# Three resident experts instead of two, and streamed experts taken in pairs of turns

### Which function is being tuned?

```python
scores = softmax(h @ w_router)                        # 576 tokens (512 + 64), D = 1024, 16 experts
sel = scores + b_router
best_group = argmax(sum of the top 2 of each group of 4 experts)
idx = top_k(sel within best_group, 2)                 # two experts for each token
w_sel = scores[idx] / sum(scores[idx])
act = silu(h @ w_gate[e]) * (h @ w_up[e])             # w_gate, w_up: 1024 x 512 f32, 2 MB each
y = sum over the two e of w_sel * (act @ w_down[e])   # w_down: 512 x 1024 f32, 2 MB
x = layer_norm(alpha * x + g_f * y)
```

### Which lines change?

Three experts are residents now, one after the other in buffer A: the one with most tokens in four parts, the next in two, the third in one, at the very end. Thirteen experts are streamed. Experts 0, 1 and 6 of the order have blocks of their own; 2 and 3, 4 and 5, 7 and 8, 9 and 10, 11 and 12 are pairs. In a turn of a pair TensorE takes one tile of each of the two experts (up, up, down, down); a pair has as many turns as the larger of the two has tiles. TensorE waits for gate and up weights in each `up`. After a pair the queue asks for gate and up of the two experts that follow, each as soon as the last up matmuls from that buffer are through, and then for both down weights. The adaLN weights of the next layer and the rows for the second LayerNorm go to other slots, and the table and the arithmetic that fills it change with the order of blocks.

```diff
-STREAMED = EXPERTS - 2
+RESIDENTS = 3
+STREAMED = EXPERTS - RESIDENTS
-PARTS = 3
-BLOCKS = [kind for g in range(2 * PARTS) for kind in (("s", 2 * g), ("s", 2 * g + 1), ("r", g))] + [("s", 12), ("s", 13)]
+BLOCKS = [("s", 0), ("s", 1), ("r", 0), ("p", 2), ("r", 0), ("p", 4), ("r", 0), ("s", 6), ("r", 0), ("p", 7), ("r", 1), ("p", 9),
+          ("r", 1), ("p", 11), ("r", 2)]
+WIDTH = [1 if kind == "s" else 2 for kind, _ in BLOCKS]
+BLOCK_PLACE = [n if kind == "s" else n + 1 if kind == "p" else EXPERTS - 1 - n for kind, n in BLOCKS]
+SHARE = [8 if kind != "r" else (1, 2, 4)[n] for kind, n in BLOCKS]
+EXTRA = [0, 0, 7, 0, 5, 0, 3, 0, 1, 0, 6, 0, 2, 0, 4]
...
-             [0, 1, 3, 4, 6, 3, 8, 2, 6, 3, 8, 2]]
+             [3, 4, 0, 1, 2, 3, 8, 6, 2, 3, 8, 6]]
...
@@ SyncE
-                for r in range(2):
...
-                        load_expert(BUF_A, bass.ds(res, 1), tiles_to("r", PARTS - 1))
-                    for n in range(2 if r == 0 else 8, 8 if r == 0 else STREAMED):
-                        load_expert((BUF_B, BUF_C)[n % 2], bass.ds(e, 1), tiles_to("s", n - 2))
...
+                for k, (kind, n) in enumerate(BLOCKS):
+                    if kind == "s" and n + 2 < STREAMED:
+                        load_expert((BUF_B, BUF_C)[n % 2], expert_of(SEATS.index(n + 2)), base + end_of_table(sp, k) + 1)
+                    if kind == "p" and n + 2 < STREAMED:
+                        passed = base + end_of_table(sp, k)
+                        after = [m for m in range(2) if n + m + 2 < STREAMED]
+                        experts = [expert_of(SEATS.index(n + m + 2)) for m in after]
+                        for m in after:
+                            buffer = (BUF_B, BUF_C)[(n + m) % 2]
+                            sp.wait_ge(up_mm, passed + m)
+                            load_k(buffer[0], up_rows("w_gate", experts[m]))
+                            load_k(buffer[1], up_rows("w_up", experts[m]))
+                        for m in after:
+                            sp.wait_ge(y_mm, passed + m)
+                            load_f((BUF_B, BUF_C)[(n + m) % 2][2], experts[m])
+                    if kind == "r" and n + 1 < RESIDENTS and ("r", n) not in BLOCKS[k + 1:]:
+                        load_expert(BUF_A, expert_of(len(SEATS) - RESIDENTS + n + 1), base + end_of_table(sp, k) + 1)
...
-                block_passed("r", 2 * PARTS - 1)
+                block_passed(13)
...
                     load_ada(l + 1, 0)
                     load_ada(l + 1, 1)
-                    block_passed("s", STREAMED - 2)
+                    block_passed(14)
@@ TensorE
-                base = pe.value_load(table[0:1, T_BASE:T_BASE + 1], min_val=0, max_val=DEPTH * MAX_TILES)
+                ends = [end_of_table(pe, k) for k in range(-1, N_BLOCKS)]
+                found = [(turns_of_table(pe, k), ends[k]) for k in range(N_BLOCKS)]
...
+                    pe.wait_ge(landed[buffer[0]], LANDED * fills[buffer[0]])
+                    pe.wait_ge(landed[buffer[1]], LANDED * fills[buffer[1]])
...
                         else:
-                            up(buffer, 0, start + g * 2, True)
-                            up(buffer, 1, start + g * 2 + 1, False)
-                            down(buffer, 0, start + g * 2, True)
-                            down(buffer, 1, start + g * 2 + 1, False)
+                            up(used[0], 0, start + g * 2, True)
+                            up(used[-1], 1, start + g * 2 + 1, False)
+                            down(used[0], 0, start + g * 2, True)
+                            down(used[-1], 1, start + g * 2 + 1, False)
```

More of the change, by code:

```diff
@@ L146, in build @@
         ln_b_bc = reg_h[:, 3 * D:4 * D]
-        gate2_bc = slot(2)[:, 0:2 * D].rearrange("p (s c) -> p s c", s=2)
-        ln2_g_bc = slot(2)[:, 2 * D:3 * D]
-        ln2_b_bc = slot(2)[:, 3 * D:4 * D]
+        gate2_bc = slot(6)[:, 0:2 * D].rearrange("p (s c) -> p s c", s=2)
+        ln2_g_bc = slot(6)[:, 2 * D:3 * D]
+        ln2_b_bc = slot(6)[:, 3 * D:4 * D]
         route_t = [reg_h[:, 4096:4608].rearrange("p (k t) -> p k t", k=4),
@@ new lines, in build @@
+        turns_b, tiles_b, end_b, start_b, ones_b = (reg_m[:, o + 50 + n * N_BLOCKS:o + 50 + (n + 1) * N_BLOCKS] for n in range(5))
+        res_vals = reg_m[:, o + 126:o + 138].rearrange("p (v r) -> p v r", r=2)
+        keys_e = reg_m[:, o + 138:o + 170].rearrange("p (n e) -> p n e", n=2)
+        res_wide = reg_m[:, o + 202:o + 394].rearrange("p (v r e) -> p v r e", v=6, r=2)
+        res_by_e = reg_m[:, o + 394:o + 506].rearrange("p (v e) -> p v e", v=7)
+        past = reg_m[:, o + 506:o + 746].rearrange("p (n t e) -> p n t e", n=3, t=TILES)
@@ L389, in block_of_table, with turns_of_table, end_of_table, after_all @@
         def block_of_table(eng, k):
[L390 to L395, removed]
+            return turns_of_table(eng, k), end_of_table(eng, k - 1)
+        def turns_of_table(eng, k):
+            most = NTOK // TILE if k < FIXED else NTOK // (2 * TILE)
+            return eng.value_load(table[0:1, T_COUNT + k:T_COUNT + k + 1], min_val=1, max_val=most)
+        def end_of_table(eng, k):
+            if k < 0:
+                return 0
+            return eng.value_load(table[0:1, T_END + k:T_END + k + 1], min_val=sum(WIDTH[:k + 1]), max_val=MAX_TILES)
+        def after_all(eng, base, tiles):
+            return base + tiles
         def turns_after(eng, turns, n_tiles):
@@ L453, in _ @@
                     numbers = a["plan"].rearrange("a c -> (a c)")
-                    for to, first, last in ((0, 0, EXPERTS), (EXPERTS + FIXED, EXPERTS + FIXED, 48 + STREAMED), (66, 48 + STREAMED, 129)):
+                    for to, first, last in ((0, 0, EXPERTS), (EXPERTS + FIXED, EXPERTS + FIXED, 2 * EXPERTS), (PLAN, 51 + STREAMED, 51 + STREAMED + TM)):
                         sp.dma_start(plan[:, to:to + last - first], numbers[first:last].partition_broadcast(P)).then_inc(setup_in, LANDED)
@@ L541, in _, with expert_of @@
-                block_passed("r", 2 * PARTS - 1)
+                def expert_of(seat):
+                    at = T_EXPERT + seat
+                    return bass.ds(sp.value_load(table[0:1, at:at + 1], min_val=0, max_val=EXPERTS - 1), 1)
+                sp.wait_ge(mixout_mm, TILES * (l + 1))
+                res = expert_of(len(SEATS) - RESIDENTS)
+                load_k(BUF_A[0], up_rows("w_gate", res))
+                load_k(BUF_A[1], up_rows("w_up", res))
+                load_f(BUF_A[2], res)
@@ new lines, in block_passed @@
+                def block_passed(k):
+                    sp.wait_ge(y_mm, base + end_of_table(sp, k) + 1)
+                for k, (kind, n) in enumerate(BLOCKS):
[15 more added lines that the diff above has]
+                        load_expert(BUF_A, expert_of(len(SEATS) - RESIDENTS + n + 1), base + end_of_table(sp, k) + 1)
+                    if k == 2 and l + 1 < DEPTH:
+                        load_b_ada(l + 1)
+                        load_small(sp, l + 1)
@@ L652, in _, with gather @@
                 pool.wait_ge(table_ready, l + 1)
-                tiles = pool.value_load(table[0:1, T_TILES:T_TILES + 1], min_val=EXPERTS, max_val=MAX_TILES)
-                base = pool.value_load(table[0:1, T_BASE:T_BASE + 1], min_val=0, max_val=DEPTH * MAX_TILES)
                 h_quarters = h_dram.rearrange("t (q c) -> (t q) c", q=4)
-                def gather(c, turn, at):
-                    i, buffers = base + at, landing_of[c]
+                def gather(c, turn, i, at):
+                    buffers = landing_of[c]
                     n, first = len(buffers), buffers[0]
@@ L675, in _ @@
                         following = block_of_table(pool, k + 1)
-                    c = kind_of(k)
+                    one, other = f"s{n % 2}", f"s{1 - n % 2}"
                     with pool.Fori(0, n_tiles) as g:
-                        gather(c, turns[c] + g, start + g * len(landing_of[c]))
-                    turns[c] = turns_after(pool, turns[c], n_tiles)
+                        if kind == "s":
+                            gather(one, turns[one] + g, base + start + g, start + g)
+                        elif kind == "p":
+                            gather(one, turns[one] + g, base + start + g * 2, start + g)
+                            gather(other, turns[other] + g, base + start + g * 2 + 1, start + n_tiles + g)
+                        else:
+                            gather("r", turns["r"] + g, base + start + g * 2, start + g * 2)
+                    for c in {"s": (one,), "p": (one, other), "r": ("r",)}[kind]:
+                        turns[c] = turns_after(pool, turns[c], n_tiles)
+                tiles = end_of_table(pool, N_BLOCKS - 1)
                 pool.wait_ge(y_out, LANDED * (base + tiles + 1))
@@ L693, in _ @@
                 pick_rows(4)
+                base = after_all(pool, base, tiles)
             for n, s in ((2 * DEPTH, new_conv_out), (2 * DEPTH, k_out[0]), (3 * DEPTH, k_out[1]), (TILES * DEPTH, v_out)):
```

(87 more changed lines are left out.)

187 lines of the change are left out of this document (82 added, 105 removed).

### What did one profiled run look like?

How to read it: one execution, slowest core, us unless ns; L and a number is a source line. 1 busy time by engine, 2 the same in 40 slices (tenths; PEclk the granted TensorE clock), 3 DMA queues, 4 the chain that set the end, 5 groups by cost and what they waited for, 6 DMA issues and landing times.

```text
span 1554.0 us, 31538 instructions
## 1 busy us (share of the span) xinstructions
PE 1248.3 (80%) x12223; PEld 689.3 (44%) x12223; DVE 710.4 (46%) x1475; ACT 372.1 (24%) x977; POOL 161.8 (10%) x254
## 2 busy tenths in 40 slices
PE   3799988879459998996779999787954998867854
PEld 1454544434235755553244455343432555534531
DVE  1389625657722222221649973464773222211118
ACT  0200145510113323323020012562010333221220
POOL 0000000000011221120200000000001221101120
PEclk9899998879679999998889999896976999999987
DMA  9976220151488899989685622006146899999332
GB/s 330 337 286 230 78 85 14 33 194 41 183 316 321 309 372 403 387 312 358 225 325 217 216 93 78 14 14 220 41 182 260 307 363 349 407 410 406 129 104 99
DMA packets 114632, 351.52 MB, mean 226 GB/s; under 512 B 9342, under 2 KB 9640, under 8 KB 114526
## 3 DMA queue, kind: packets, MB, share of 16 engines
q1 hardware_dynamic: 95694, 290.79, 49.1%
q0 software_dynamic: 14272, 46.85, 8.5%
q10 hardware_dynamic: 4560, 12.46, 2.3%
HBM read 320.80 MB, written 29.28 MB: 225 GB/s over the span
## 4 chain that ended last, share of the span: by engine, by line
PE 53%; DVE 19%; DMA 13%; ACT 5%; issue 4%; SPq 3%; DVEq 1%; ACTq 1%; POOLq 0%; POOL 0%
PE pair L1705 15%; PE pair L1486 11%; PE pair L1646 7%; PE pair L1717 6%; DVE reg_m L1031 3%; DVE ring L1031 3%; PE pair L1473 2%; ACT reg_m L879 2%; DMA reg_m<-h_scratch,slot_now 2%; DMA reg_w<-in_w_up 2%; DMA ring<-in_w_up 2%; DMA y_scratch<-reg_m 2%; DMA ring<-in_w_gate 1%; DMA ring<-in_w_down 1%; PE pair L1589 1%
## 5 line engine op out<-in xcount | busy, mean ns | idle before, releaser
L1705 PE MATMUL pair<-ring,reg_m 128*32 128x256 f32 x4672 | 266.0, 383 | 27.7 <-DVE reg_m L1336 25.2
L1705 PEld LDWEIGHTS pair<-ring,reg_m 128*32 128x32 f32 x4672 | 159.0, 111 | 130.7 <-issue 46.4
L1343 DVE TENSOR_TENSOR reg_m<-reg_m,pair 128x128 f32<-128x128 f32 x95 | 27.3, 287 | 377.7 <-ACT reg_m L871 375.0
L879 ACT ACTIVATE reg_m<-pair 32x256 f32<-32x256 f32 x380 | 142.9, 376 | 180.4 <-PE pair L1717 126.3
L1486 PE MATMUL pair<-ring,reg_w 128*128 128x512 f32 x384 | 179.6, 616 | 5.7 <-DVE ring L999 5.7
L1717 PE MATMUL pair<-ring,reg_m 128*32 128x256 f32 x2336 | 136.0, 379 | 22.5 <-DVE reg_m L1347 22.5
L1473 PE MATMUL pair<-reg_w,ring 128*128 128x512 f32 x256 | 118.2, 616 | 7.7 <-DMA ring<-in_w_in 4.8
L1646 PE MATMUL pair<-ring,reg_m 128*128 128x512 f32 x256 | 115.4, 613 | 0.0
L1486 PEld LDWEIGHTS pair<-ring,reg_w 128*128 128x128 f32 x384 | 72.3, 196 | 94.9 <-issue 93.2
L1717 PEld LDWEIGHTS pair<-ring,reg_m 128*32 128x32 f32 x2336 | 82.3, 110 | 69.9 <-issue 29.3
L1336 DVE STREAM_TRANSPOSE reg_m<-reg_m 128x256 f32<-128x256 f32 x95 | 58.3, 636 | 100.5 <-issue 61.1
(11 more groups left out here) (302 smaller groups left out, 1334.3 us busy)
## 6 DMA issues: line engine op xcount, KB each, us to landing
ring<-in_w_gate SPq DMA_DIRECT2D x18, 2048.0 KB, 8.5
ring<-in_w_up SPq DMA_DIRECT2D x18, 2048.0 KB, 12.8
ring<-in_w_down SPq DMA_DIRECT2D x18, 2048.0 KB, 11.4
reg_w<-in_w_gate SPq DMA_DIRECT2D x14, 2048.0 KB
reg_w<-in_w_up SPq DMA_DIRECT2D x14, 2048.0 KB, 12.0
reg_w<-in_w_down SPq DMA_DIRECT2D x14, 2048.0 KB, 12.3
ring<-in_w_ada SPq DMA_DIRECT2D x12, 2048.0 KB, 12.9
ring<-in_w_in SPq DMA_DIRECT2D x10, 2048.0 KB, 10.3
```

What stands on the lines that cost most here:

```text
L879: ins = A(y_row[b][:, q * Q:(q + 1) * Q], bank(2 + b)[q * TILE:(q + 1) * TILE, 0:Q], ACT.Copy)
L1343: V.tensor_tensor(act_row[b], silu_g[b], bank(b)[:, P:2 * P], ALU.mult).then_inc(act_done, 1)
L1705: ins = mm(bank(b)[q * TILE:(q + 1) * TILE, 0:2 * P].rearrange("p (s c) -> p s c", s=2), tok_t[b][:, k, :], both[:, :, c:c + P], start=(k ...
```

### What were the times without the change?

| what | us |
|---|---|
| median of three runs | 1560.01 |
| the profiled execution, its own time | 1555.7 |
| its span in the trace | 1554.0 |
| TensorE busy with matmuls | 1248.3 (80%) |
| VectorE busy | 710.4 (46%) |
| first up matmul of the experts in layer 0; last down matmuls start | 445.70; 724.80 (+ 1.93) |
| the same in layer 1 | 1188.66; 1497.06 (+ 1.93) |
| mean DMA rate over the span | 226 GB/s |

### Did it help?

Faster: a run takes 1.7% less time than it did.

The changed kernel took 1531.43 us, the median of four runs (1528.96 to 1532.73), against 1557.16 us for the kernel before in the same comparison. The ratio is 0.9831, with a 95% interval of 0.9801 to 0.9862: 26 us faster, 1.7%. The profiled execution has a span of 1529.1 us (1554.0 before).

The account below looks back on a forecast made before the run. TensorE was taken to bound layer 0's experts; in layer 1 TensorE, then the weight stream, then TensorE again. The terms gave 1560 - 14 - 36 + 2 = 1512 us, range 1494 to 1534.

Parts of the forecast that it names:

- The sum: Whole kernel: 1560 us, less 14 in layer 0, less 36 in layer 1, plus 2 for adaLN weights, giving 1512 us.
- Layer 0, 14 us less: Experts of layer 0: pair savings less the costs of the third resident and of waits for weights, net about 14 us less.
- 20 for the pairs: Layer 0: five pairs of streamed experts save 20 us of TensorE.
- 4 for the third resident: Layer 0: the third resident, one tile in a turn of two, costs 4 us.
- two waits: Layer 0: second and third residents' weights, asked for one pair (10.4 us) ahead, cost some 2 us of waiting each time.
- the 4.1 forecast: Pair turn: two tiles take 10.4 us instead of 14.5, so each pair saves about 4.1 us of TensorE.
- Layer 1, 36 us less: Experts of layer 1: walking through the blocks gives 274 us instead of 310, thus 36 us less.
- These two terms: Layer 1: last weights in some 12 us earlier; largest formerly streamed expert, as a resident in four turns, 11 us less.
- TensorE's own pair savings hide behind the stream: Layer 1: TensorE's pair and turn savings stay hidden until the last weights are in, about 237 us after the start.
- the early refill of gate slots: Weight queue, layer 1: freed gate slots refilled before the pair's down is done, so the queue hardly rests; some 12 us earlier.
- The next layer's adaLN weights: Between layers: these weights now queue behind the third resident, 2 us more.
- The way to slower: Layer 1: two-turn resident parts (21 us) make pairs wait some 15 us; with layer 0 likewise, 1575 us; slower 0.03.

### Why was the prediction right about the direction and 19 us too low?

In what follows a resident is an expert whose weights stay in one buffer while its tiles are worked off in several parts. The streamed experts pass through the other two buffers in turn. A pair turn takes one tile of each of two streamed experts, both up parts before both down parts, where the kernel before took them one after the other.

The kernel became 26 us faster because the experts of layer 1 take 274.2 us instead of 310.3, and those of layer 0 275.7 instead of 281.0. Against it stand 18 us in the two layers together for 30 table reads on TensorE ahead of the first tile.

Read block by block from the two traces of layer 1, the streamed experts 2 to 12 take 84.2 us instead of 114.3. Only 4.4 of these 30.1 us are shorter waits for weights (11.7 us instead of 16.1). The other 25.7 us are won in the turns themselves, 4.3 for each of six pair turns. The third largest expert takes 41.6 us instead of 52.8, and all the other blocks together take 5.2 us more.

Edits of the changed kernel show that each part is needed. With the two experts of every pair taken one after the other, layer 1 is 16.9 us longer; with the eight tiles of the third largest expert taken one at a time, 13.1 us. With the first resident's eight turns as 3, 3, 1, 1 instead of 2, 2, 2, 2, it is 15.6 us longer, because TensorE then waits 25.7 us for weights. Together that is more than 36 us, so these costs overlap.

Point by point:

- **The sum left out the table reads; this is the step that failed.** It had a term for layer 0, one for layer 1 and one for the next layer's weights, and took for granted that the experts start when their tokens are there. The kernels' code shows the cause: TensorE used to read three entries ahead of its first block and the rest inside single turns, where it waits for an activation anyway, and now it reads 30 first. At 0.64 us each that is 19.13 us of idle time where there had been 10.16, ended by the gather of tokens. With twelve of the reads moved to where TensorE waits for VectorE, the kernel took 1515.87 us, and 28 unused reads put into the kernel before made it 21 us slower.
- **The whole sum: 48 us less was forecast, 26 came.** In the traces the reads cost 18.2 us, layer 0 gained 8.6 us less than forecast, the stretch between the layers 4.2 us more, and layer 1 what was forecast. That the kernel with twelve reads moved lies only 4 us from the forecast 1512 us is luck: the misses that are left in it have opposite signs, and the forecast started from 1560 us for a kernel before that measured 1557.16 us beside the changed one.
- **Layer 0, 14 us less was forecast, 5.4 came.** The forecast's own terms give 12 and not 14: 20 for the pairs, less 4 for the third resident, less 2 each for two waits. From the start of each block to the start of the next, the five pairs take 56.5 us; before, ten streamed experts took 72.3 (86.7 us for experts 2 to 13, ten twelfths of it). Of the 56.5 us 3.2 are waits for weights (1.37 and 0.75 us for the second and third residents, 1.08 for a down part), so without them a pair turn saves 3.8 us, near the 4.1 forecast. The residents take 190.2 us in 18 turns instead of 179.0 in 17, and the expert that became one had taken 7.2, so it cost 4.0 us, as forecast. What the sum had nothing for are 4.2 us lost at the second tile, where ScalarE's store of y took 3.33 us to hand over (0.41 before), and 2.1 us at the lone expert 6, which waited 2.4 us for its down weights.
- **Layer 1, 36 us less was forecast, 36.1 came, and the agreement is in part luck.** The last weights come 242 us after the first up, 16 us sooner than before, where 237 and 12 were forecast, and the third resident's four turns are as costed. These two terms, 12 and 11 us, make 23 of the 36; the rest was not itemized. (A load of 6.3 MB at 410 GB/s less a tenth is 17.1 us and not the 17.5 of the forecast, 5 us over thirteen loads.) "TensorE's own pair savings hide behind the stream" was wrong: 25.7 us were won in the turns, and with the pairs taken apart layer 1 was 16.9 us longer while the waits for weights fell only from 11.7 to 6.0 us. The pace of layer 1 is set by both in turn, TensorE and the stream.
- **Why the stream runs well was put on the wrong cause.** The prediction named the early refill of gate slots. The kernel before asked for gate and up as early, in the same helper, and with the order of loads of before the time was 1531.05 us, the same. What keeps the queue at 395 to 408 GB/s are the short even stretches between the needs for new weights: with 3, 3, 1, 1 turns the rate of the first 120 us fell from 372 to 321 GB/s.
- **The next layer's adaLN weights, 2 us more forecast,** came out as 2.2 us less between the end of layer 0's experts and the next slot matmuls. No run isolates this.
- **The way to slower, parts of two turns too short for two experts,** would have had each pair wait 15 us. TensorE waited for weights for 11.7 us in all of layer 1: a pair and two resident turns take 32 us (1238.84 to 1271.07), close to the 35 us that two experts need. Long parts first, the 3, 3, 1, 1 turns, are what produced such waits (11.0 and 7.9 us).

The Trainium skill, page "HBM Reference", section "Specifications (TRN2)", says that a core streaming alone gets about 425 GB/s and about 358 when both cores of a pair stream. This case's full stretches lie at 395 to 410 GB/s, token rows and stores included, above the shared figure and below the other.

### What carries over to other kernels?

When a change moves the reads of a table that steers the loops, count them and ask what the engine would be waiting for at that place: in existing waits they are nearly free (twelve of them lengthened such a wait by 0.3 us), and in a row ahead of the first tile all but the time that the engine would have waited for its tokens is lost. When a stream of weights feeds buffers that come free by blocks, split the resident work evenly between the blocks, so that two arrivals about fit into each gap; a total that balances is not enough. Where a few loads land before one unit of work, their order is worth little if the last of them decides.

### What did the runs show of the hardware that was not expected?

A read of one table entry from SBUF into a TensorE register, one after the other, takes 0.63 to 0.64 us: 19.13 us for 30, 11.33 us for 18, 19.97 us for 31. The trace shows it only as idle time ended by "issue". The Trainium skill, page "Runtime: NRT & Kernel Launch", section "Instruction fetch mechanics", puts a register load from HBM at about 200 ns each even in bulk; the reads of this case, which are from SBUF, measure three times that.

In layer 0 ScalarE took 3.33 us to hand over the store of the first tile's y, while the second tile ran (3.0 to 3.3 us in each of the six traces with the new blocks). The same store took 0.41 us in the kernel before and takes 0.33 us in layer 1. TensorE waited 4.3 us behind it. What causes it was not tested.
